# A decoder layer on eight cores: three more raw slots, early lower bounds, x's high parts first, and 53 unread products on TensorE

## The chip, the cores and the metric

The kernel runs on the 8 cores of one Trainium2 chip, without exchange between them. Each core computes 32 of the 256 prompt positions and has room for two sample sequences of 4 positions, 40 rows in all, and reads every weight itself. The metric is the device time in microseconds of the slowest core.

## The reference, cut to what matters

One layer, two token groups. A mixer is followed by a SwiGLU block:

```python
u = rms_norm(x, norm_g) @ w_in                       # 2048 x 5632, split into q f i g (HGRN2) and q k v (attention)
log_f = logaddexp(log_lb, log1p(-lb) + log_sigmoid(z))   # lb from lower_bounds, a softmax over the layers
oa, state = hgrn2_scan(silu(qa), log_f, (1 - lb) * sigmoid(-z), va, state)
oa = rms_norm(oa, gn) * silu(ga)
ob = sliding_window_attention(rms_norm(qb), rms_norm(kb), vb, sink, bias)
x = x + concat([oa, ob]) @ w_out                     # 2048 x 2048
h = rms_norm(x, norm_ffn)
x = x + (silu(h @ w_gate) * (h @ w_up)) @ w_down     # 2 x 2048 x 5632, 5632 x 2048
```

All data are fp32. The weights come to about 201 MB for each core.

## The kernel before, in words

**Slabs.** The weights are cut into 192 slabs of [128, 2048] fp32 (1 MB), and everything is ordered by them. Slabs 0 to 43 are w_in in the order `W_IN_ORDER`: f0, f1 (0 to 7), kv and qb0 in turn (8 to 15), i0 and qb1 in turn (16 to 23), i1 with two of qa0/qa1 after each (24 to 35; i1 ends with slab 33), g0, g1 (36 to 43). Slabs 44 to 59 are w_out, 60 to 147 w_gate and w_up, 148 to 191 w_down.

**What a slab goes through.** SP issues its load into one of five raw slots (`load`, L358), waiting for the low part of slab i-5. ScalarE copies it, rounded, into `wh` (`high`, L503). VectorE writes the rest, raw minus high, into `wl` (`low`, L789). TensorE multiplies the high and the low part with the stationary rows (L1155 and L1159 for the two x tiles of 128 columns; L1167/L1170, L1178/L1181 and L1190/L1193 for the 40 own rows), and counts the slab in `used`. `wh` and `wl` have three slots each, so ScalarE and VectorE wait for `used` of slab i-3. Products with fp32r operands take 512 columns each. The products of plain fp32 operands (attention, decay sums, states) are two instructions each.

**The order around it.** Each engine has a hand-written list: before slab i, `at(i)` on ScalarE, VectorE and POOL and `before(i)` on TensorE run the mixer's steps due there. Engines meet through semaphores alone, and each executes in order. So a step that waits holds up every slab behind it on its engine.

**The start.** x comes in 8 quarter tiles. For each, VectorE multiplies by the gains (L794), ScalarE rounds (`x_high`, L508), VectorE takes the rest (`x_low`, L801). For slabs 1 to 3 ScalarE does `high(i)` and then two `x_high`. `lower_bounds` go to `parts` by a POOL transfer (L414) that waits for x's second quarter tile. VectorE subtracts at slab 5, ScalarE takes the exponential at slab 6, VectorE makes 1-lb and the floored lb at slab 7 (L877 to L881), and POOL writes them to HBM (L435) and broadcasts them to 128 partitions (L438), behind its steps on x. The first user is the forget gate's chain on VectorE (L899) at slab 11.

**Slabs 32 to 54.** The attention scores, softmax, turned probabilities and values (before slabs 32, 37 and 40), ten decay level units (`level_sums` before slab 34+u, exponential on ScalarE at 35+u (L663), product on VectorE at 35+u (L987), `level_turned` 36+u, `level_products` 37+u, masks on VectorE 38+u), the first state (before 47), the output (before 49), its transposes (before 51) and the sum into x are woven between slabs.

**Regions.** `reg_x` (32 KB in each partition) holds x's high and low tiles until i1 is multiplied (slab 33), and then the mixer's output `mix` and the SwiGLU's `inner`.

## Time and profile before

| | us |
|---|---|
| median of 3 runs | 711.66 (706.98 to 725.0) |
| the profiled execution | 710.32 |
| its span, slowest core (7) | 708.5 |
| spans of the 8 cores | 701.0 to 708.5 |
| TensorE busy | 560.1 (79%) |
| VectorE busy | 561.1 (79%) |
| ScalarE busy | 468.1 (66%) |
| HBM traffic | 302 GB/s over the span |

The page of the profile shows one execution on the slowest core. Its slices tell in which part of the span an engine or the DMA was busy. The stretches give the same as numbers, with the granted TensorE clock (1.00 is 2.4 GHz, 0.50 is 1.2 GHz). In the timeline the bracket gives the idle time before an instruction and what ended it; several instructions alike stand in one row with their count (x4).

### The profile page before, as it was taken

The page shows a single profiled execution, that of the slowest core. Times are in us where ns is not written, and L with a number is a line of the kernel's source. Part 1 is how long each engine was busy: PE and PEld are TensorE (multiplying, and loading weights), DVE is VectorE, ACT ScalarE, POOL GpSimd, SP SyncE. Part 2 cuts the span into 40 slices and gives each one's busy share as a digit, 9 for nine tenths or more (in the row PEclk, how much of TensorE's full clock was granted, in tenths as well). Part 3 has the DMA queues.
Part 4 walks back from the last instruction along what each step waited for, and adds up shares of the span by engine and source line. Part 5 has one row for each costly group of instructions (what it writes and reads, how often), then busy time and mean ns, then how long its engine had stood idle before and what let it go on. Part 6 is the DMA issues. An engine that isn't in the chain of part 4 may idle for free.

```text
span 708.5 us, 6386 instructions; the slowest of 8 cores (701.0 to 708.5 us)
## 1 busy us (share of the span) xinstructions
PE 560.1 (79%) x2295; PEld 361.7 (51%) x2295; DVE 561.1 (79%) x440; ACT 468.1 (66%) x410; POOL 19.4 (3%) x34
## 2 busy tenths in 40 slices
PE   3999799999888897877897866767767768676675
PEld 2787466876555655544564533434434444343343
DVE  3754798786958968989897888887888878777778
ACT  3659576675849576786666576676767666656665
POOL 1201000000000000000000000000000000000000
PEclk9999899999968897999889899999999989999999
DMA  8999769987747769999999999999999999999993
GB/s 229 308 337 315 232 203 317 307 288 226 262 174 214 238 225 297 321 341 344 337 329 329 328 332 337 346 341 334 339 343 346 339 335 332 335 342 344 339 339 125
DMA packets 34503, 213.39 MB, mean 301 GB/s; under 512 B 5773, under 2 KB 6477, under 8 KB 9976
## 3 DMA queue, kind: packets, MB, share of 16 engines
q1 hardware_dynamic: 32744, 207.23, 87.8%
q0 software_dynamic: 1728, 5.76, 3.0%
q8 instruction: 18, 0.29, 0.2%
q14 instruction: 13, 0.11, 0.1%
HBM read 210.97 MB, written 2.90 MB: 302 GB/s over the span
## 4 chain that ended last, share of the span: by engine, by line
DMA 39%; DVE 24%; PE 20%; ACT 9%; issue 7%; SPq 1%; POOL 0%; DVEq 0%; ACTq 0%
DMA raw<-in_weights 35%; DVE wl L789 18%; ACT wh L503 7%; PE bank L1155 5%; PE bank L1170 3%; PE bank L1159 3%; DMA reg_h<-lb_rows 2%; PE bank L1167 1%; PE bank L1193 1%; PE bank L1219 1%; DMA lb_rows<-parts 1%; PE bank L1181 1%; DVE reg_s L1062 1%; PE bank L1178 1%; PE bank L1343 1%
## 5 line engine op out<-in xcount | busy, mean ns | idle before, releaser
L789 DVE TENSOR_TENSOR wl<-raw,wh 128x2048 fp32r<-128x2048 f32 x192 | 438.3, 2290 | 102.4 <-ACT wh L503 98.1
L503 ACT ACTIVATE wh<-raw 128x2048 fp32r<-128x2048 f32 x191 | 364.8, 1914 | 155.4 <-DMA raw<-in_weights 130.0
L1170 PE MATMUL bank<-wl,own_s 128*104 128x512 f32 x448 | 137.2, 430 | 76.3 <-DVE wl L789 75.6
L1170 PEld LDWEIGHTS bank<-wl,own_s 128*104 128x104 f32 x448 | 73.7, 180 | 136.2 <-DVE wl L789 115.8
L1167 PE MATMUL bank<-wh,own_s 128*104 128x512 f32 x448 | 134.7, 425 | 2.6 <-ACT wh L503 2.2
L1167 PEld LDWEIGHTS bank<-wh,own_s 128*104 128x104 f32 x448 | 76.4, 179 | 37.2 <-ACT wh L503 8.5
L1155 PE MATMUL bank<-wh,reg_x 128*128 128x512 f32 (+1 forms) x320 | 81.9, 410 | 12.8 <-ACT wh L496 10.3
L1155 PEld LDWEIGHTS bank<-wh,reg_x 128*128 128x128 f32 (+1 forms) x320 | 60.2, 190 | 31.1 <-ACT wh L496 10.3
L1181 PE MATMUL bank<-wl,reg_x 128*104 128x512 f32 x176 | 53.1, 426 | 28.3 <-DVE wl L789 28.2
L1178 PE MATMUL bank<-wh,reg_x 128*104 128x512 f32 x176 | 50.9, 412 | 6.1 <-DVE ga L807 5.8
L1181 PEld LDWEIGHTS bank<-wl,reg_x 128*104 128x104 f32 x176 | 28.2, 176 | 51.2 <-DVE wl L789 43.9
L1159 PE MATMUL bank<-wl,reg_x 128*128 128x512 f32 (+1 forms) x160 | 39.7, 390 | 0.0
L1178 PEld LDWEIGHTS bank<-wh,reg_x 128*104 128x104 f32 x176 | 28.8, 174 | 20.1 <-DVE ga L807 6.2
L1159 PEld LDWEIGHTS bank<-wl,reg_x 128*128 128x128 f32 (+1 forms) x160 | 28.9, 181 | 7.7
L1193 PE MATMUL bank<-wl,reg_x 128*104 128x512 f32 x64 | 19.1, 422 | 9.3 <-DVE wl L789 9.2
L1190 PE MATMUL bank<-wh,reg_x 128*104 128x512 f32 x64 | 19.5, 429 | 2.8 <-DVE reg_x L1046 2.8
L1193 PEld LDWEIGHTS bank<-wl,reg_x 128*104 128x104 f32 x64 | 10.5, 177 | 17.2 <-DVE wl L789 14.1
L516 ACT ACTIVATE parts<-bank 40x512 f32<-40x512 f32 x28 | 16.5, 589 | 2.6 <-PE bank L1170 2.2
L663 ACT ACTIVATE qb<-bank 104x512 f32<-104x512 f32 x10 | 6.0, 600 | 15.1 <-PE bank L1239 15.0
L1190 PEld LDWEIGHTS bank<-wh,reg_x 128*104 128x104 f32 x64 | 11.1, 183 | 8.4 <-DVE reg_x L1046 3.5
L987 DVE TENSOR_TENSOR reg_h<-qa,qb 104x512 f32<-104x512 f32 x10 | 6.9, 686 | 7.5 <-PE bank L1309 4.3
L807 DVE TENSOR_TENSOR ga<-bank,parts 40x512 f32<-40x512 f32 x13 | 8.8, 677 | 0.1
(269 smaller groups left out, 359.3 us busy)
## 6 DMA issues: line engine op xcount, KB each, us to landing
raw<-in_weights SPq DMA_DIRECT2D x191, 1024.0 KB, 11.1
reg_h<-in_x_a SPq DMA_DIRECT2D x4, 256.0 KB, 9.6
raw<-in_weights SPq DMA_DIRECT2D x4, 256.0 KB, 8.5
reg_h<-in_x_b SPq DMA_DIRECT2D x4, 256.0 KB, 10.4
reg_s<-in_state_in POOLq DMA_DIRECT2D x2, 512.0 KB, 6.3
sample_state<-reg_s POOLq DMA_DIRECT2D x2, 512.0 KB, 10.3
qa<-in_n_a SPq DMA_DIRECT2D x1, 512.0 KB, 20.3
qb<-in_n_a SPq DMA_DIRECT2D x1, 512.0 KB, 22.1
```

Source lines behind the costliest of these rows:

```text
L503: nc.scalar.activation(wh[:, i % WH, :], raw[:, i % RAW, :], ACT.Copy).then_inc(high_done, 1)
L516: nc.scalar.activation(parts[0:OWN, n % 2, :], bank[b][LOW:STAT, :], ACT.Copy).then_inc(s["lo_done"], 1)
L789: tt(wl[:, i % WL, :], raw[:, i % RAW, :], wh[:, i % WH, :].bitcast(F32), ALU.subtract).then_inc(low_done, 1)
L807: ins = tt(to, bank[b][0:OWN, :], parts[0:OWN, n % 2, :], ALU.add)
L1155: mm(out[t], x[t][:, 4 * q + k, rows[t]], hi[:, k, :], start=(q == 0 and k == 0 and x is xh), stop=False)
L1159: ins = mm(out[t], xh[t][:, 4 * q + k, rows[t]], lo[:, k, :], start=False, stop=(q == 3 and k == 3))
L1167: mm(bank[b][0:STAT, :], own_s[:, slot[4 * q + k], :], hi[:, k, :], start=(q == 0 and k == 0), stop=False)
L1170: ins = mm(bank[b][0:STAT, :], own_s[:, slot[4 * q + k], :], lo[:, k, :], start=False, stop=(q == 3 and k == 3))
L1178: mm(bank[n][0:STAT, :], stat, hi[:, n, :], start=first, stop=False)
L1181: ins = mm(bank[n][0:STAT, :], stat, lo[:, n, :], start=False, stop=False)
L1190: mm(bank[n][0:STAT, :], stat[:, 4 * half + k, :], hi[:, k, :], start=False, stop=False)
L1193: ins = mm(bank[n][0:STAT, :], stat[:, 4 * half + k, :], lo[:, k, :], start=False, stop=(half == 1 and k == 3))
```

## The change

It consists of these parts.

- **Three more raw slots**, `raw_more`, laid over the first 24 KB of `reg_x`. They are used from slab 39 (`MORE_FROM`, after a wait for i1's last product) to slab 68 (`MORE_TO` is 69). A table made ahead gives each slab its slot and the slab that it waits for: i-8 for slabs 42 to 70, i-5 from slab 71 on. `mix` moves behind the new slots. The clearing of the unused columns is split: `mix` at slab 37 as before, `inner` on POOL once the low part of slab 68 is done.
- **Early lower bounds.** POOL issues their load at once; VectorE waits for it ahead of its first slab, ScalarE takes the exponential ahead of slab 0, VectorE's five operations stand between x's first two quarter tiles, the write to HBM follows, and the broadcasts go out after x's last low part. Two constants are loaded after x's sixth quarter tile instead of the second.
- **x's high parts first.** For slabs 1 to 3 ScalarE does the two `x_high` ahead of `high(i)`.
- **Dry products.** 36 products of a cleared region of `own_s` go to bank 7 before slab 0. POOL's and ScalarE's later writes to `own_s` wait for them.
- **53 unread products** of 64 x 512 go to rows 0 to 63 of bank 5 or 7, ahead of everything else before slabs 39 (8), 40 (4), 42 (3), 44 (8), 47 (6), 50 (4), 51 (8) and 52 (12).
- **VectorE's steps.** The gate product of qa's second half moves from slab 40 to 39, its diagonal (two operations) from 40 to 41, `k_til` from 44 to 45, `k_hat` from 44 to 47.
- **kv** is summed in bank 6 instead of 0 and no longer waits for the forget gate's first sigmoids.

```diff
+DRY_RUNS = 36
+KEEP_BUSY = {39: (8, 5), 40: (4, 5), 42: (3, 5), 44: (8, 5), 47: (6, 5), 50: (4, 7), 51: (8, 7), 52: (12, 7)}
+MORE, MORE_FROM, MORE_TO = 3, end("i1") + RAW, S_FFN + 9
+def raw_slots():
+    free, slots, before, count, uses = [], [], [], [], {}
+    for i in range(N_SLABS):
+        if i < RAW:
+            free.append((i, None))
+        if i == MORE_FROM:
+            free[0:0] = [(RAW + n, None) for n in range(MORE)]
+        slot, last = free.pop(0)
+        while slot >= RAW and i >= MORE_TO:
+            slot, last = free.pop(0)
...
-TILES = {"f0": (0, 1), "f1": (2, 3), "kv": (0, 5), "i0": (4, 2), "i1": (0, 5)}
+TILES = {"f0": (0, 1), "f1": (2, 3), "kv": (6, 5), "i0": (4, 2), "i1": (0, 5)}
...
-                if i >= RAW:
-                    sp.wait_ge(low_done, i - RAW + 1)
-                sp.dma_start(raw[:, i % RAW, :], weights[i]).then_inc(raw_in[i % RAW], 16)
+                if RAW_BEFORE[i] is not None:
+                    sp.wait_ge(low_done, RAW_BEFORE[i] + 1)
+                if i == MORE_FROM:
+                    sp.wait_ge(s["used"], end("i1"))
+                sp.dma_start(raw_of(i), weights[i]).then_inc(raw_in[RAW_SLOT[i]], 16)
...
-            pool.wait_ge(x_in[1], 16)
             pool.dma_start(lbs[:, 0, :], bass.AP(lower_d.tensor, 0, [[P, 8], [1, P]])).then_inc(s["lower_in"], 16)
...
+            pool.wait_ge(s["lb_small"], 1)
+            pool.dma_start(bass.AP(lb_rows.tensor, 0, [[P, 8], [1024, 2], [1, P]]), lbs[:, 0:2, :]).then_inc(s["lb_out"], 16)
+            pool.wait_ge(x_in[5], 16)
...
             pool.wait_ge(s["xl_done"], 8)
+            pool.wait_ge(s["lb_out"], 16)
+            for n, to in enumerate((one_lb, floor_lb)):
+                pool.dma_start(to, bass.AP(lb_rows.tensor, 1024 * n, [[0, P], [1, 1024]])).then_inc(s["lb_in"], 16)
+            pool.wait_ge(s["dry_done"], 1)
...
+                if i == MORE_TO:
+                    pool.wait_ge(low_done, MORE_TO)
+                    nc.gpsimd.memset(inner[:, :, OWN:LOW].bitcast(F32), 0.0).then_inc(s["x_zero"], 1)
...
+            act.wait_ge(s["lb_sub"], 1)
+            nc.scalar.activation(lbs[:, 0, :], lbs[:, 0, :], ACT.Exp).then_inc(s["lb_exp"], 1)
             for i in range(N_SLABS):
                 if i:
                     at(i)
-                    high(i)
                     if i < 4:
                         x_high(2 * i)
                         x_high(2 * i + 1)
+                    high(i)
...
-                if i == 44:
+                if i == 45:
                     dve.wait_ge(s["mixl_done"], 1)
                     nc.vector.scalar_tensor_tensor(out=k_til[0], in0=ka[0], scalar=const[:, C_PREV:C_PREV + 1], in1=w_end[0],
                                                    op0=ALU.mult, op1=ALU.mult).then_inc(s["k_til_done"], 1)
+                if i == 47:
                     dve.wait_ge(s["k_til_done"], 1)
                     tt(k_hat[0:OWN], w_end[0][0:OWN], ka[0][0:OWN], ALU.mult).then_inc(s["k_hat_done"], 1)
...
+            nc.vector.memset(dry.bitcast(F32), 0.0).then_inc(s["dry_set"], 1)
             nc.vector.memset(krs[:, :, :], 1.0)
+            dve.wait_ge(s["lower_in"], 16)
+            tt(lbs[:, 0, :], lbs[:, 0, :], lbs[:, 0, :], ALU.subtract).then_inc(s["lb_sub"], 1)
...
+            def dry_runs():
+                pe.wait_ge(s["dry_set"], 1)
+                for n in range(DRY_RUNS):
+                    ins = mm(bank[7][:, :], dry[:, 0:P], dry, start=True, stop=True)
+                ins.then_inc(s["dry_done"], 1)
...
+            def keep_busy(n, b):
+                for _ in range(n):
+                    mm(bank[b][0:LOW, :], sums01[:, 0:LOW], sums01[:, 0:BLK], start=True, stop=True)
             def before(i):
+                if i in KEEP_BUSY:
+                    keep_busy(*KEEP_BUSY[i])
...
                     if name == "kv" and q == 0:
-                        pe.wait_ge(s["z_sig"], 2)
                         pe.wait_ge(s["line_copied"], 2)
```

## Rows read from the trace of the kernel before

**Rows 1.** The page's 40 slices, 17.7 us each: GB/s moved.

```profile
GB/s 229 308 337 315 232 203 317 307 288 226 262 174 214 238 225 297 321 341 344 337 329 329 328 332 337 346 341 334 339 343 346 339 335 332 335 342 344 339 339 125
```

**Rows 2.** Stretches: us, busy us and count by engine, granted clock, DMA share, GB/s.

```profile
275.00:325.00 50.00, 39.61 (x159) 24.35 (x157) 47.44 (x40) 39.05 (x39) 0.00 (x0) 0.97 0.98 330
325.00:700.00 375.00, 275.13 (x1046) 164.52 (x1044) 307.51 (x199) 250.84 (x164) 2.68 (x3) 0.96 0.99 335
```

**Rows 3.** Timeline, 316 to 334 us: start, us, instruction, idle time before and its releaser.

```profile
320.92 4.48 DVE L789 TENSOR_TENSOR wl<-raw,wh 128x2048 fp32r<-128x2048 f32 x2
...
324.27 1.92 ACT L503 ACTIVATE wh<-raw 128x2048 fp32r<-128x2048 f32 x1 [1.66 <-DMA raw<-in_weights]
...
332.79 1.91 ACT L503 ACTIVATE wh<-raw 128x2048 fp32r<-128x2048 f32 x1 [0.38 <-DMA raw<-in_weights]
```

**Rows 4.** Spans and mean granted clock of two cores.

```profile
core 0: 706.8 us, clock 0.952
...
core 7: 708.5 us, clock 0.944
```

**Rows 5.** Chain that ended last: start, us, what.

```profile
27.66 3.93 PE bank L1155 x16
```

**Rows 6.** Timeline, 9 to 53 us, and the page's issue of the lower bounds.

```profile
10.32 1.22 PE L1155 MATMUL bank<-wh,reg_x 128*128 128x512 f32 x2 [10.32 <-ACT wh L496]
...
12.49 6.17 PE L1155 MATMUL bank<-wh,reg_x 128*128 128x512 f32 x14 [0.95 <-DVE reg_x L801]
...
16.59 1.91 ACT L503 ACTIVATE wh<-raw 128x2048 fp32r<-128x2048 f32 x1 [3.31 <-DMA raw<-in_weights]
...
18.41 0.62 ACT L508 ACTIVATE reg_x<-reg_s 128x512 fp32r<-128x512 f32 x1
...
49.69 0.93 DVE L877 RECIPROCAL parts<-parts 8x128 f32<-8x128 f32 x1
...
parts<-in_lower POOLq DMA_DIRECT2D x1, 4.0 KB, 5.8
```

**Rows 7.** Timeline, 70 to 83 us.

```profile
75.21 1.22 DVE L899 TENSOR_TENSOR reg_h<-reg_h,reg_l 128x1024 f32<-128x1024 f32 x1 [4.78 <-DMA reg_h<-lb_rows]
...
81.55 2.03 PE L1170 MATMUL bank<-wl,own_s 128*104 128x512 f32 x4 [5.23 <-DVE wl L789]
```

**Rows 8.** Stretches of 82 to 248 us, columns as in rows 2.

```profile
82.00:101.00 19.00, 18.90 (x73) 12.11 (x71) 18.86 (x14) 12.74 (x12) 0.00 (x0) 0.88 0.71 207
101.00:165.00 64.00, 64.00 (x272) 47.67 (x272) 51.18 (x47) 46.79 (x44) 1.75 (x3) 1.00 0.91 292
225.00:248.00 23.00, 18.57 (x110) 13.68 (x107) 22.46 (x23) 15.29 (x16) 0.55 (x1) 0.85 0.73 245
```

**Rows 9.** Line L358 from 200 to 240 us: seven issues of slabs.

```profile
DMA to landing us min/median/max: 4.8/5.0/7.7
```

**Rows 10.** The same stretch and the same low part in cores 7 and 1.

```profile
199.00:217.00 18.00, 17.45 (x58) 11.17 (x56) 12.14 (x13) 7.28 (x15) 2.04 (x3) 0.53 0.44 149
...
199.00:217.00 18.00, 16.95 (x95) 11.39 (x95) 16.17 (x18) 11.81 (x26) 2.04 (x3) 0.91 0.57 197
...
215.27 2.29 DVE L789 TENSOR_TENSOR wl<-raw,wh 128x2048 fp32r<-128x2048 f32 x1 [0.83 <-ACT wh L503]
...
210.68 2.29 DVE L789 TENSOR_TENSOR wl<-raw,wh 128x2048 fp32r<-128x2048 f32 x1 [0.86 <-ACT wh L503]
```

**Rows 11.** Timeline at the idle places of slabs 39, 44 and 52.

```profile
197.20 0.48 PE L1239 MATMUL bank<-own_lf,sums 128*104 128x512 f32 x1 [1.76 <-ACT qb L663]
...
228.53 1.22 DVE L927 TENSOR_TENSOR reg_l<-reg_l,reg_h 40x1024 f32<-40x1024 f32 x1
...
231.21 0.73 PE L1321 MATMUL bank<-lv_t 128*40 128x40 f32 x8 [2.33 <-DVE kv_b L1009]
...
269.32 2.04 PE L1190 MATMUL bank<-wh,reg_x 128*104 128x512 f32 x4 [2.77 <-DVE reg_x L1046]
...
273.16 1.92 ACT L503 ACTIVATE wh<-raw 128x2048 fp32r<-128x2048 f32 x1 [4.60 <-PE bank L1193]
```

More of the change, by code:

```diff
@@ L114 @@
 UNITS = 2 * len(LEVELS)
+DRY_RUNS = 36
[11 more added lines that the diff above has]
+            slot, last = free.pop(0)
+        slots.append(slot)
+        before.append(last)
+        uses[slot] = uses.get(slot, 0) + (i > 0)
+        count.append(uses[slot])
+        free.append((slot, i))
+    return slots, before, count
+RAW_SLOT, RAW_BEFORE, RAW_COUNT = raw_slots()
 DECAY = ((0, 5), (3, 6))
-TILES = {"f0": (0, 1), "f1": (2, 3), "kv": (0, 5), "i0": (4, 2), "i1": (0, 5)}
+TILES = {"f0": (0, 1), "f1": (2, 3), "kv": (6, 5), "i0": (4, 2), "i1": (0, 5)}
 OWN_BANK = {"qb0": 7, "qb1": 1, "qa0": 7, "qa1": 1, "g0": 0, "g1": 6}
@@ L213, in layer_kernel, with raw_of @@
         raw = sb("raw", [P, RAW, SLAB])
+        def raw_of(i):
+            slot = RAW_SLOT[i]
+            return raw[:, slot, :] if slot < RAW else raw_more[:, slot - RAW, :]
         wh = sb("wh", [P, WH, SLAB], F32R)
         wl = sb("wl", [P, WL, SLAB], F32R)
+        with nc.sbuf_tensor("raw_more", [P, MORE, SLAB], F32) as raw_more:
+            pass
         reg_x = sb("reg_x", [P, 4 * D], F32R)
@@ L259, in layer_kernel @@
         va = [reg_h[:, 2, :], reg_h[:, 5, :]]
-        mix = reg_x[:, NF * STAT:(NF + KD) * STAT].rearrange("p (k t) -> p k t", k=KD)
+        mix = reg_x[:, MORE * SLAB:MORE * SLAB + KD * STAT].rearrange("p (k t) -> p k t", k=KD)
+        dry = own_s[:, :, :].rearrange("p k t -> p (k t)")[:, 0:BLK]
         x_raw = [[reg_h[:, 3 * t + q // 2, 512 * (q % 2):512 * (q % 2) + 512] for q in range(4)] for t in range(2)]
@@ L321, in layer_kernel @@
             ss2_done ms2_done rt2_done rstd2 gsig gs_done inner_done inner_t inh_done inl_done y_done y_sent
-            pool_outs seq_dve seq_act seq_pool""".split()
+            dry_set dry_done pool_outs seq_dve seq_act seq_pool""".split()
         s = {n: ctx.enter_context(nc.semaphore(n)) for n in names}
-        raw_in = [ctx.enter_context(nc.semaphore(f"raw_in{i}")) for i in range(RAW)]
+        raw_in = [ctx.enter_context(nc.semaphore(f"raw_in{i}")) for i in range(RAW + MORE)]
         first_in = [ctx.enter_context(nc.semaphore(f"first_in{k}")) for k in range(PIECES)]
@@ L432, in _ @@
             nc.gpsimd.memset(s_bias, NEG).then_inc(s["bias_set"], 1)
-            pool.wait_ge(s["lb_small"], 1)
-            pool.dma_start(bass.AP(lb_rows.tensor, 0, [[P, 8], [1024, 2], [1, P]]), lbs[:, 0:2, :]).then_inc(s["lb_out"], 16)
-            pool.wait_ge(s["lb_out"], 16)
-            for n, to in enumerate((one_lb, floor_lb)):
-                pool.dma_start(to, bass.AP(lb_rows.tensor, 1024 * n, [[0, P], [1, 1024]])).then_inc(s["lb_in"], 16)
             pool.wait_ge(s["ssq_done"], 1)
@@ L558, in at @@
                     act.wait_ge(s["used"], end("kv"))
-                    nc.scalar.activation(kv_a[:, :], bank[0][:, :], ACT.Copy, scale=rs[:, 0:1]).then_inc(s["kv_done"], 1)
+                    nc.scalar.activation(kv_a[:, :], bank[6][:, :], ACT.Copy, scale=rs[:, 0:1]).then_inc(s["kv_done"], 1)
                     nc.scalar.activation(kv_b[0:B_KEYS, :], bank[5][0:B_KEYS, :], ACT.Copy, scale=rs[0:B_KEYS, 2:3])\
@@ L871, in at @@
                         x_low(2 * i + t)
[L872 to L881 removed]
+                        if i == 0 and t == 0:
+                            lower_bounds()
                 if i == 8:
```

42 lines of the change are left out of this document (20 added, 22 removed).

## Prediction

> **What bounds the kernel now.** I read the slices first, then the stretches, the waits of the slab work, and last the timeline where the bound changes hands. The kernel streams 192 slabs of weights of 1 MB. In the slices [rows 1] the rate stays near 335 GB/s from the 18th slice on and swings between 174 and 321 in the ten before it. By stretches [rows 2] the 16 DMA engines are busy 0.98 and 0.99 of the time from 275 us on, at 330 and 335 GB/s. A slab (1.049 MB) then takes about 3.15 us, against 1.9 us for its split on ScalarE and 2.2 us for its low part on VectorE [rows 3]. So the last 390 us are set by the stream. They get shorter only if the stream gets there earlier. In the first 300 us the stream is fed late instead: slab i is issued when VectorE has finished slab i-5, and VectorE, ScalarE and TensorE pass work to each other there.
>
> The place where it changes hands is slabs 70 to 75 [rows 3]. VectorE works without a gap on the low parts of slabs 70 and 71 from 320.92 us (4.48 us for both, so slab 70 ends near 323.2). ScalarE has just begun to wait for DMA, 1.66 us before slab 72. Slab 75, issued when slab 70's low part is done, is picked up by ScalarE at 332.79, after a wait of 0.38 us for its landing. That is 9.6 us after its issue.
>
> The end therefore moves by what the low part of slab 70 moves, plus what a deeper queue takes out of those 9.6 us. All sums are against the profiled execution: 710.3 us with a span of 708.5 (1.8 us lie around it). It stands 1.3 us under the median of 711.66 and 3.3 over the lowest run; I carry its differences over as they are. Of the cores I use two spans [rows 4]: 7 is the slowest (708.5), 0 stands at 706.8.
>
> **Start: 36 dry products, x's high parts first.** Slab 0's first products run at 6.17 us for 14, 0.44 us each [rows 6], the lower level of 1.2 GHz; in the chain [rows 5] 16 products of slab 2 take 3.93 us, 0.24 us each, the upper level of 2.4 GHz. [...] What follows is an order on ScalarE: the weights of slab 1 are split at 16.59, and only then x's high part, at 18.41; slab 2's products start at 27.66 for the same reason. The swap hands TensorE its x 1.9 us sooner but its weights 1.2 us later, so it can't give more than about 2. Against it stands the lower bounds' load at the head of VectorE's and ScalarE's queues. It took 5.8 us to land [rows 6]; issued near 0.8 it lands near 6.6. Everything of both engines is queued behind it, first x's gains, yet TensorE waits for the first weights' split until 10.32 in any case. The five small operations after it, of which the longest takes 0.93 us and the others a quarter of that each (1.9 us in all, estimated), then push x's second tile by about 1 us. I take a gain of **1.0**, between -1 and 2.5.
>
> **Lower bounds.** VectorE idles 4.78 us at 75.21 for the broadcast that ends the chain of small transfers, and TensorE 5.23 us at 81.55 for VectorE [rows 7]. The transfers now leave near 9 and 33 us instead of 52 and 58, so this stall goes. What is late next is VectorE itself, which is busy 18.86 of the 19 us to 101; it starts all of that 4.8 us earlier, and TensorE, busy 64.00 of the 64 us to 165, passes it on [rows 8]. SP's bias transfers (7 for each of slabs 17 to 20) wait for the bias line, which now has no broadcasts ahead of it on POOL's queue; they shift along. POOL's queue order changes nowhere else that someone waits for: clearing own_s now also waits for the dry products, which end well before x's last low part that it waits for anyway. I take **4.8**; 3.5 if half of the next stall shows up, 6 if TensorE's low clock at 83 us goes too. Moving kv to bank 6 removes a wait that the broadcast chain leaves under 0.5 us: nothing, covered by slab 7's products.
>
> **Three more slots.** From slab 39 on a slab is issued at the low part of slab i-8, so the stream may run 3 more slabs ahead, 3 x 3.18 = 9.5 us at 330 GB/s. SP's new wait at slab 39 (all of i1 multiplied) ends by 177.9 us, before the 178.6 at which that issue stood, and queues nothing behind it for longer. But slabs 71 and later are back at i-5, and VectorE is not ahead: slab 75 can't be issued before slab 70 is done, and where the queue was nearly empty a slab landed 4.8 us after issue at best [rows 9]. Of 9.6 us 4.8 remain. So **4.8**, between 0 (the landing stays as slow as now) and 9.5 (the whole lead). The clearing of the inner region is split in two, the second part on POOL after slab 68's low part, five slabs before ScalarE writes there: nothing.
>
> **53 unread products and the moved VectorE steps.** From 199 to 217 us core 7 has a granted clock of 0.53 and core 1 of 0.91, for the same instructions [rows 10]. Core 7's low part of slab 41 starts at 215.27, core 1's at 210.68: the low clock costs 4.6 us there. The products stand where TensorE idles: 1.76 us at 197.20 before slab 39, 2.33 us at 231.21 (slab 44), 2.77 us at 269.32 (slab 52) [rows 11]. If they hold the clock up, core 7 gains 4.6 us; but the time is that of the slowest core, and core 0, with no such loss, stands only 1.7 us lower. Hence **1.7**, between 0 and 4.6. In the last stretch slab 52 pays the low clock (2.04 us for 4 products) and ScalarE waits 4.60 us for it at 273.16 [rows 11]. At the upper level slab 52 is about 1.7 us shorter. Against this, 8 products stand ahead of the output's transposes and 6 ahead of the first state, about 1.4 us each if the engine isn't idle. VectorE's moves (k_til one slab later, k_hat, 1.22 us at 228.53, three) free TensorE for 2.33 us at slab 44, but VectorE is busy 22.46 of the 23 us from 225 [rows 8], so they only re-deal its work; POOL's load of x waits for k_hat some 5 us more and has 35 us to spare. I take **1.5**, between -2 and 3.
>
> The Trainium skill ("TensorE: Matmul & The Clock Gate", in its part on the warmup mystery) says that the moment at which the clock rises changes from run to run. The trace agrees so far that cores with one program differ, 0.53 against 0.91 in [rows 10]. By that rule the slowest core may still fall, and the last two terms would be 0 instead of 3.2; the third rival carries that.
>
> Sum: 1.0 + 4.8 + 4.8 + 1.7 + 1.5 = 13.8; 710.3 - 13.8 = **696.5 us**.
>
> **The rivals.** (1) The slots add nothing. With the stream full a slab needs 9 to 11 us to land, and the lead of 9.5 us is given back at slabs 71 to 75, where three slots vanish. For it: VectorE is the bound at slab 70 and gains nothing from slots. Against it: the queue is then nearly empty, as in [rows 9]. Time: 710.3 - 9.0 = 701.3.
> (2) The whole lead comes through, and the clock stays up in all eight cores: 1.0 + 4.8 + 9.5 + 1.7 + 3.0 = 20, so 690.3. For it: ScalarE's first long DMA waits stand just behind slab 70, so that the compute side has a little to give once fed early. Against it: the gapless VectorE row.
> (3) The clock is up in some cores only, and the products stand in line. Then 1.7 and 1.5 are gone, and of 53 x 0.24 = 12.7 us some 2 show beyond the idle 6.9 us of the three gaps: 701.7 us.
> (4) Slower than before: the clock does not answer at all. The dry products take 36 x 0.44 = 15.8 us and end at 17.0, 6.7 after TensorE's present first product; the 53 take 23.3 us, of which 6.9 lie in gaps, so 16.4 stand in line. 710.3 + 6.7 + 16.4 - 4.8 - 4.8 = 723.8. It decides if the granted clock stays at the lower level through 200 to 275 us although the products run. Against it: in the chain the clock is up by 27 us after less work than that.
>
> **Chances.** Forecast 0.43 (its own spread 692 to 701), (1) 0.17, (2) 0.20, (3) 0.15, (4) 0.05. The likeliest case is the forecast. The range of 688 to 706 takes in (1), (2), (3) and the bounds of the single terms, and leaves out (4) and the tails. Two per cent of 711.66 is 14.2 us, about what a measurement can tell; the line runs at 697.4, through the forecast. Faster by more: 0.6 of the forecast and all of (2), 0.47 with a sliver of the rest. Slower by more: 0.03, half of (4). Within: 0.50.
>
> **What would show it.** VectorE has no idle time for lb_rows near 70 us, and the low part of slab 17, now ending at 104.5, ends near 98.7. The granted clock is near 1 from 199 to 217 us in the slowest core too. Slab 75 is picked up about 5 us after slab 70's low part, not 9.6. From there slabs come at 3.15 us as before. I am wrong if this last gap is unchanged (first rival), if it closes because slab 70 itself comes earlier than the terms say (second), or if TensorE shows products standing while ScalarE or VectorE waits for it (third and fourth).

## The result, and the profile after

The changed kernel takes **713.54 us** (median of 16 runs, 710.92 to 729.89), the kernel before 709.19 in the 16 runs made beside it (706.98 to 726.58). The ratio is **1.0058, with a 95% interval of 1.0040 to 1.0077**: 4.1 us slower, between 2.8 and 5.5. The forecast of 696.5 us and its range of 688 to 706 both miss, and so does the sign. (In some executions of a kernel the cores of one die show a lower granted clock and the time is some 2% longer: ratios and mean spans leave these runs out, and the two traces that fell into one, `rows_late` and `mid_no_more`, are read only up to slab 17.)

| changed kernel | us |
|---|---|
| the profiled execution | 716.57 |
| its span, slowest core (7) | 714.8 |
| spans of the 8 cores | 698.0 to 714.8 |
| TensorE / VectorE / ScalarE busy | 571.6 / 563.2 / 468.9 |

The page's slices, 17.9 us each, to be laid beside [rows 1]:

```profile
PEclk9899999999998899999999999999999989999997
...
GB/s 119 295 280 327 261 243 205 331 324 294 242 356 232 210 301 217 312 248 292 331 322 335 338 325 338 338 350 335 332 336 344 342 342 326 339 349 344 341 340 110
```

The first slice moved 119 GB/s where it had moved 229. From the 20th slice on the rate is that of before. So something is lost in the first 18 us. The timeline of core 7 shows it (SPq is SyncE's queue of issues; a row of several issues runs from its first to its last):

```profile
6.88 0.65 SPq L385 DMA_DIRECT2D reg_h<-in_x_b  x1
...
15.95 0.33 SPq L393 DMA_DIRECT2D raw<-in_weights  x1
16.32 0.43 SPq L385 DMA_DIRECT2D reg_h<-in_x_a  x1
...
22.70 1.91 ACT L542 ACTIVATE wh<-raw 128x2048 fp32r<-128x2048 f32 x1 [4.90 <-DMA raw<-in_weights]
...
24.75 1.62 PE L1207 MATMUL bank<-wh,reg_x 128*128 128x512 f32 x3 [6.57 <-ACT wh L542]
...
26.96 6.33 SPq L393 DMA_DIRECT2D raw<-in_weights  x3
```

SP issues nothing from 7.5 to 15.95 us. The issue at 15.95 is slab 1's, which left at 6.64 us before. It stands right behind the low part of slab 0 (13.63 to 15.92 us), x's later quarters stand behind it, and slab 3 waits in the same way until 26.96. The cause is in the table that the change puts in place of "slab i-5". `raw_slots` puts **one** slot into the free list at each of the first five slabs, but each slab also takes one and gives it back. So slab 1 takes slot 0, which slab 0 has just given back, and must wait for slab 0's low part. Slab 3 waits for slab 1's, 5 for 2's, 7 for 3's, and only from slab 9 on does a slab wait for the one five before it. Slabs 2, 4, 6 and 8 wait for no low part of their own, but stand behind the others in SP's queue. All eight cores show it: slab 1 is issued at 15.1 to 16.6 us, against 5.1 to 7.3 before.

What it did to TensorE's clock, and what the stall of [rows 7] and the stretch of [rows 10] became, in core 7:

```profile
10.00:21.00 11.00, 8.18 (x37) 6.42 (x35) 6.18 (x7) 4.06 (x7) 0.56 (x1) 1.00 0.52 184
21.00:28.00 7.00, 3.25 (x8) 2.60 (x9) 3.36 (x3) 2.34 (x2) 1.11 (x2) 0.51 0.92 264
...
199.00:217.00 18.00, 15.73 (x80) 9.84 (x79) 13.28 (x16) 11.18 (x14) 0.20 (x1) 0.96 0.96 332
...
83.25 1.22 DVE L939 TENSOR_TENSOR reg_h<-reg_h,reg_l 128x1024 f32<-128x1024 f32 x1
...
110.07 2.29 DVE L829 TENSOR_TENSOR wl<-raw,wh 128x2048 fp32r<-128x2048 f32 x1
```

The DMA share of 10 to 21 us is 0.52, and TensorE, without slab 1, falls to the lower clock (0.51). The first user of the lower bounds starts at 83.25 without a wait: that stall is gone. The low part of slab 17 ends at 112.36, where the prediction asked for 98.7. From 199 to 217 us the clock is 0.96 in place of 0.53, yet from the low part of slab 33 to that of slab 70 core 7 takes 148.5 us, and took 149.0 (145.8 and 146.0 in the mean of the cores).

### The profile page after: what moved, and what is told of

Same layout as the page of the kernel before. It is cut to its first block, busy times and chain, and to the rows that moved or that the text cites. A ratio compares the mean times of both kernels' runs of the same rounds, so it can differ in the third digit from the quotient of the medians.

```text
span 714.8 us, 6569 instructions; the slowest of 8 cores (698.0 to 714.8 us)
## 1 busy us (share of the span) xinstructions
PE 571.6 (80%) x2384; PEld 371.3 (52%) x2384; DVE 563.2 (79%) x441; ACT 468.9 (66%) x410; POOL 18.5 (3%) x35
## 4 chain that ended last, share of the span: by engine, by line
DMA 32%; PE 22%; DVE 20%; ACT 10%; issue 6%; DVEq 0%; ACTq 0%
DMA raw<-in_weights 32%; DVE wl L829 16%; ACT wh L542 8%; PE bank L1222 4%; PE bank L1207 4%; PE bank L1219 2%; PE bank L1211 2%; PE bank L1245 2%; PE bank L1242 1%; PE bank L1233 1%; PE bank L1230 1%; PE bank L1271 1%; DVE reg_s L1104 1%; PE bank L1395 0%; PE bank L1453 0%
## 5 line engine op out<-in xcount | busy, mean ns | idle before, releaser
L829 DVE TENSOR_TENSOR wl<-raw,wh 128x2048 fp32r<-128x2048 f32 x180 | 412.2, 2295 | 115.5 <-ACT wh L542 111.6
L542 ACT ACTIVATE wh<-raw 128x2048 fp32r<-128x2048 f32 x179 | 341.7, 1914 | 155.1 <-DMA raw<-in_weights 141.5
L1222 PE MATMUL bank<-wl,own_s 128*104 128x512 f32 x448 | 133.5, 421 | 78.3 <-DVE wl L829 77.6
L1222 PEld LDWEIGHTS bank<-wl,own_s 128*104 128x104 f32 x448 | 71.1, 174 | 136.9 <-DVE wl L829 118.1
L1219 PE MATMUL bank<-wh,own_s 128*104 128x512 f32 x448 | 130.7, 415 | 1.7 <-ACT wh L542 1.5
L1219 PEld LDWEIGHTS bank<-wh,own_s 128*104 128x104 f32 x448 | 74.2, 174 | 34.9 <-ACT wh L542 6.6
L1207 PE MATMUL bank<-wh,reg_x 128*128 128x512 f32 (+1 forms) x320 | 80.0, 404 | 9.0 <-ACT wh L542 9.0
L1233 PE MATMUL bank<-wl,reg_x 128*104 128x512 f32 x176 | 53.3, 426 | 28.0 <-DVE wl L829 27.9
L1233 PEld LDWEIGHTS bank<-wl,reg_x 128*104 128x104 f32 x176 | 28.7, 177 | 50.4 <-DVE wl L829 42.4
L829 DVE TENSOR_TENSOR wl<-raw_more,wh 128x2048 fp32r<-128x2048 f32 x12 | 27.3, 2284 | 5.1 <-ACT wh L542 5.0
L542 ACT ACTIVATE wh<-raw_more 128x2048 fp32r<-128x2048 f32 x12 | 22.7, 1907 | 3.2 <-PE bank L1245 3.2
L701 ACT ACTIVATE qb<-bank 104x512 f32<-104x512 f32 x10 | 6.0, 603 | 13.5 <-PE bank L1291 13.5
```

The lines of the kernel that those rows point to most:

```text
L542: nc.scalar.activation(wh[:, i % WH, :], raw_of(i), ACT.Copy).then_inc(high_done, 1)
L829: tt(wl[:, i % WL, :], raw_of(i), wh[:, i % WH, :].bitcast(F32), ALU.subtract).then_inc(low_done, 1)
L1207: mm(out[t], x[t][:, 4 * q + k, rows[t]], hi[:, k, :], start=(q == 0 and k == 0 and x is xh), stop=False)
L1219: mm(bank[b][0:STAT, :], own_s[:, slot[4 * q + k], :], hi[:, k, :], start=(q == 0 and k == 0), stop=False)
L1222: ins = mm(bank[b][0:STAT, :], own_s[:, slot[4 * q + k], :], lo[:, k, :], start=False, stop=(q == 3 and k == 3))
L1233: ins = mm(bank[n][0:STAT, :], stat, lo[:, n, :], start=False, stop=False)
```

## The experiments

All times are ratios to the kernel before. Kernels of one group ran beside each other and beside the kernel before on one chip; groups 2 to 5 ran on four different chips. Beside the slowest core, which sets the time, I use a steadier number: the mean span of the eight cores, less that of the kernel before in the same group. (For the first group the spans of the kernel before are not on record.) The columns of slabs give the end of the low part, or the time from one slab's to another's, a mean over the eight cores of the one profiled execution; the kernel before has its trace from the first group. Two warnings on small differences. The kernel before itself has mean spans of 701.0 to 704.0 us in the groups 2 to 5, so traces of different groups can be 3 us apart at the end without any change of the kernel. And kernels of one group that are the same up to slab 39 differ by up to 1.1 us at slabs 10 and 17 (`fix_table`, `fix_no_more`, `fix_no_products`: 74.6, 75.5, 75.7 and 103.7, 104.6, 104.7).

| kernel | group | ratio (95%) | mean span, us | slab 2 | 10 | 17 | 52 to 60 | 70 to 80 |
|---|---|---|---|---|---|---|---|---|
| before | 1 | 1 | 0 | 30.3 | 72.3 | 104.7 | 26.2 | 29.1 |
| changed | 1 | 1.0058 (1.0040 to 1.0077) | | 32.0 | 80.5 | 109.5 | 24.8 | 27.9 |
| fix_table | 2 | 0.9981 (0.9960 to 1.0002) | -1.1 | 27.4 | 74.6 | 103.7 | 24.8 | 27.7 |
| before_with_table | 2 | 1.0108 (1.0078 to 1.0137) | +5.7 | 32.9 | 77.0 | 110.1 | 26.3 | 28.7 |
| fix_no_more | 2 | 0.9995 (0.9980 to 1.0010) | 0.0 | 27.8 | 75.5 | 104.6 | 24.8 | 28.9 |
| fix_no_products | 2 | 1.0024 (1.0006 to 1.0042) | -0.6 | 27.6 | 75.7 | 104.7 | 26.2 | 27.9 |
| rows_mid | 3 | 0.9923 (0.9892 to 0.9954) | -5.8 | 27.5 | 70.0 | 99.6 | 24.8 | 27.4 |
| rows_late | 3 | 0.9959 (0.9909 to 1.0010) | -2.3 | 27.3 | 69.8 | 102.7 | | |
| rows_mid_no_dry | 3 | 0.9917 (0.9892 to 0.9942) | -5.9 | 27.7 | 71.2 | 100.3 | 24.8 | 27.4 |
| before_rows_mid | 3 | 0.9966 (0.9934 to 0.9999) | -2.5 | 29.9 | 71.3 | 100.7 | 26.2 | 28.3 |
| mid_no_more | 4 | 0.9994 (0.9951 to 1.0036) | -2.2 | 27.7 | 70.8 | 100.8 | | |
| mid_late_products | 4 | 0.9940 (0.9916 to 0.9964) | -5.4 | 27.5 | 70.9 | 100.2 | 24.8 | 27.5 |
| mid_x_order | 4 | 0.9934 (0.9913 to 0.9954) | -4.8 | 27.9 | 71.4 | 101.3 | 24.8 | 27.6 |
| mid_moves_undone | 4 | 0.9914 (0.9881 to 0.9946) | -4.4 | 27.8 | 71.3 | 100.8 | 24.8 | 27.5 |
| before_tables_late | 5 | 1.0001 (0.9983 to 1.0018) | -0.3 | 27.3 | 69.9 | 102.4 | 26.2 | 28.4 |
| mid_tables_early | 5 | 0.9907 (0.9887 to 0.9927) | -5.9 | 28.3 | 70.5 | 99.6 | 24.8 | 27.5 |
| mid_no_more_again | 5 | 0.9944 (0.9923 to 0.9965) | -3.3 | 27.6 | 70.8 | 100.0 | 24.8 | 28.6 |

### The slot table: mended, and put alone into the kernel before

```diff
-    free, slots, before, count, uses = [], [], [], [], {}
+    free, slots, before, count, uses = [(n, None) for n in range(RAW)], [], [], [], {}
     for i in range(N_SLABS):
-        if i < RAW:
-            free.append((i, None))
```

> The changed kernel with the free list of the slot table filled with all five slots ahead of the loop, so that slabs 1 to 4 wait for nothing and slab i from 5 on waits for the low part of slab i-5, as before; all else stays. Theory 1 (the table's first waits cost the start: slab 1 was issued at 15.95 us in place of 6.64, and slab 10's low part ended 12.9 us late): the low part of slab 17 ends near 99.5 us (104.5 before, 112.4 after), slab 70's near 317 (323.2 and 330.3), and the time is 12 to 14 us below the changed kernel's, near 700 us, a ratio to the kernel before of 0.985. Theory 2 (the products, the clock or the earlier bounds cost it, and the first waits are covered by the later stall): less than 3 us below the changed kernel, and slab 70's low part still near 328 or later.

`before_with_table` has the faulty table for five slots in the kernel before (`RAW_BEFORE`, `RAW_SLOT` and `RAW_COUNT` in `load`, `high` and `low`), and nothing else.

> The kernel before with the changed kernel's slot table put in its place for five slots, and nothing else of the change: slab 1 waits for the low part of slab 0, slab 3 for slab 1's, 5 for 2's, 7 for 3's, and from slab 9 on slab i for i-5's. Theory 1: 8 to 12 us slower than the kernel before (717 to 721 us; the low part of slab 10 ends near 83 us in place of 70.4), a little less if the stall on the lower bounds at 75 us takes up part of it, since VectorE comes to it later while the bounds land where they did. Theory 2: within 2 us of the kernel before.

Measured: the table alone makes the kernel before 1.08% slower, 7.7 us (5.5 to 9.7 by the interval, 5.7 by the mean span), around the lower end of the 8 to 12 that I expected. It doesn't do so by way of a slab 10 near 83 us: that ends at 74.3 in core 7, and at 77.0 in the mean of the cores, 4.7 us late. Mending the table takes 5.4 us off the changed kernel (1.0058 less 0.9981, by 709; the two intervals together allow 3.5 to 7.4). The two rows of `before_with_table` that answer to those above, slab 1's issue and its pick-up:

```profile
15.26 0.33 SPq L374 DMA_DIRECT2D raw<-in_weights  x1
...
20.81 1.91 ACT L519 ACTIVATE wh<-raw 128x2048 fp32r<-128x2048 f32 x1 [7.90 <-DMA raw<-in_weights]
```

So the sign of the result is the table's: without the fault the changed kernel is no slower than the kernel before. But theory 1 asked for 12 to 14 us, with slab 17's low part at 99.5 in core 7, and got 5.4 and 104.4. By the means of the cores the mended kernel is 2.9 us ahead of the kernel before at slab 2, 1.4 ahead at slab 5 (38.9 and 40.3), and 2.3 behind at slab 10. It is faster at the start and then loses more than it had gained. Something else of the change was eating it.

### Where the early bounds' gain went

The timeline of `fix_table`, core 7, and the stretch of 10 to 70 us:

```profile
31.27 0.56 POOL L466 DMA_DIRECT2D reg_l<-lb_rows  x1
...
46.84 1.92 ACT L540 ACTIVATE wh<-raw 128x2048 fp32r<-128x2048 f32 x1 [2.64 <-DMA raw<-in_weights]
...
53.03 1.92 ACT L540 ACTIVATE wh<-raw 128x2048 fp32r<-128x2048 f32 x1 [2.20 <-DMA raw<-in_weights]
...
58.31 1.91 ACT L540 ACTIVATE wh<-raw 128x2048 fp32r<-128x2048 f32 x1 [1.29 <-DMA raw<-in_weights]
...
75.33 1.22 DVE L937 TENSOR_TENSOR reg_h<-reg_h,reg_l 128x1024 f32<-128x1024 f32 x1
...
10.00:70.00 60.00, 55.15 (x234) 42.52 (x233) 31.18 (x30) 34.63 (x42) 8.16 (x15) 0.97 1.00 320
```

The last column but one of the stretch is the DMA share: 1.00 for 60 us, at 320 GB/s. In this stretch any byte that goes out earlier pushes another one back. ScalarE picks up slabs 6, 7 and 8 at the moment they land (46.84, 53.03, 58.31; before they landed at 41.48, 47.86 and 52.66 and were picked up at 45.55, 49.43 and 53.32), while slabs 9 to 12 lie landed for 2.9 to 5.7 us. The two copies of the lower bounds are 512 KB each: together one slab, 3.3 us at that rate. Issued at 31.27, they share the DMA engines with slabs 6 to 8 (6 and 7 have been issued at 21.88 and 27.88 and are still to land, 8 follows at 33.88). Issued near 54 us, they would share them with slabs that have time to spare. The Trainium skill ("DMA: Bandwidth & Descriptors", the section on queues, rings and completion order) says that a DMA engine takes turns between the queues that have work. The trace agrees so far that from 31.5 to 43 us SyncE's queue took 70% of the DMA engines' time and POOL's 28%; POOL's two copies, issued at 31.27 and 31.82, landed at 43.23 and 46.99.

`rows_mid` has the mended table and this; `rows_late` has 9 in place of 8:

```diff
             pool.wait_ge(s["xl_done"], 8)
-            pool.wait_ge(s["lb_out"], 16)
-            for n, to in enumerate((one_lb, floor_lb)):
-                pool.dma_start(to, ...)
...
             nc.gpsimd.memset(s_bias, NEG).then_inc(s["bias_set"], 1)
+            pool.wait_ge(low_done, 8)
+            pool.wait_ge(s["lb_out"], 16)
+            for n, to in enumerate((one_lb, floor_lb)):
+                pool.dma_start(to, ...)
             pool.wait_ge(s["ssq_done"], 1)
```

> The mended table, and the two copies of the lower bounds to all partitions (512 KB each) issued behind the low part of slab 7 (near 54 us) in place of 31.3 us; all else stays. Theory A (the 1 MB of them stands in a queue that is full from 10 to 70 us, so it takes one slab's time, 3.2 us, from slabs 6 to 8, which are picked up as they land: slab 6 landed at 46.8 us against 41.5 before, slab 10's low part ended 2.3 us later than before though slab 2's ended 2.9 us earlier): slab 6 lands near 43 us, slab 10's low part ends 3 to 4 us earlier (mean of the cores near 71 in place of 74.6), the copies land near 68 to 70 us, VectorE waits at most 1 us for them near 71 us, and slab 17's low part ends near 100.5 in the mean (103.7 in the mended kernel, 104.7 before): 2 to 3.5 us faster than the mended kernel, 705.5 us. Rival B (the landings of slabs 6 to 8 are late for another reason, such as x's order or the small tables in the same queue): slab 10's low part within 1 us of 74.6 and no gain.

> As the one before it, but with the copies issued behind the low part of slab 8, near 58 us, where the kernel before issued them (58.4 us). Theory A: slab 10's low part ends near 71 us, but VectorE waits 3 to 5 us for the copies (16 us from issue to landing, as before), so slab 17's low part ends 2 to 3.5 us later than with the copies at 54 us, and the time is within 1 us of the mended kernel's: the stall has only changed its place. Rival B: no difference to the copies at 54 us but the wait itself.

`before_rows_mid` is the kernel before with the bounds' small steps one slab earlier (exponential at slab 5, the five operations at slab 6) and POOL's copies behind the same `low_done` of 8.

> The kernel before with one thing alone: the small work of the lower bounds one slab earlier, so that their copies to all partitions are issued behind the low part of slab 7 (near 54.5 us in place of 58.4). Theory A: they land 3 to 4 us earlier, the wait of VectorE near 75 us (4.8 us in core 7, 2.3 to 3.3 in others) goes to under 1, slabs 9 to 12 have 5 us to spare and hide the transfer: slab 17's low part ends 2.3 to 4 us earlier, and the time is 2.5 to 4 us below the kernel before (ratio 0.995). Rival: the wait is for the queue as a whole (slabs 10 to 13 then land late), and the ratio is within 0.001 of 1.

Timeline of `rows_mid`, core 7:

```profile
43.06 1.90 ACT L541 ACTIVATE wh<-raw 128x2048 fp32r<-128x2048 f32 x1
...
53.48 1.92 ACT L541 ACTIVATE wh<-raw 128x2048 fp32r<-128x2048 f32 x1 [0.44 <-DMA raw<-in_weights]
53.59 0.56 POOL L473 DMA_DIRECT2D reg_l<-lb_rows  x1 [22.08 <-DVE wl L828]
...
70.51 1.22 DVE L938 TENSOR_TENSOR reg_h<-reg_h,reg_l 128x1024 f32<-128x1024 f32 x1
```

Of `rows_late`, core 0:

```profile
56.28 0.56 POOL L473 DMA_DIRECT2D reg_l<-lb_rows  x1 [24.71 <-DVE wl L828]
...
71.93 1.23 DVE L938 TENSOR_TENSOR reg_h<-reg_h,reg_l 128x1024 f32<-128x1024 f32 x1 [3.08 <-DMA reg_h<-lb_rows]
```

Of `before_rows_mid`, core 7:

```profile
54.33 0.57 POOL L439 DMA_DIRECT2D reg_l<-lb_rows  x1 [11.37 <-DVE wl L790]
...
71.98 1.23 DVE L900 TENSOR_TENSOR reg_h<-reg_h,reg_l 128x1024 f32<-128x1024 f32 x1 [0.42 <-DMA reg_h<-lb_rows]
```

Issued at 53.59, the copies cost little: slab 6 is picked up at 43.06 in place of 46.84, slab 8 at 53.48 in place of 58.31, and VectorE doesn't wait for the bounds at 70.51 in core 7 (over the cores 0 to 1.52 us, 0.3 in the mean). Slab 12 is now picked up as it lands, after a wait of 1.20 us. The mean low part of slab 17 ends at 99.6. The time falls by 0.58% of 709, 4.1 us (4.7 in the mean span), where 2 to 3.5 were expected; the intervals of the two ratios, taken on two chips, together allow 1.5 to 6.8. The kernel then runs at **702.14 us, 0.9923 of the kernel before**. Theory A holds and rival B falls. Issued one slab later, the wait comes back with 3.08 us in core 0 (2.6 to 4.4 over the cores, 3.4 in the mean), and slab 17 ends 3.1 us later; the time of this one rests on two runs, and its expected "within 1 us of the mended kernel" can't be told from 2 us faster. And the kernel before gains 0.34% (2.4 us) from the move alone, its wait of 4.78 us [rows 7] down to 0.42: the lower end of what I expected, and its interval (0.9934 to 0.9999) only just leaves out zero.

### The start: dry products, x's order, two tables

`rows_mid_no_dry` sets `DRY_RUNS = 1`; `mid_x_order` puts `high(i)` ahead of the two `x_high` again; both otherwise are `rows_mid`.

> The kernel with the copies at 54 us and with one unread product ahead of slab 0 in place of 36. Theory: the 36 buy the upper clock for slab 0 (its products end near 18.1 us in place of 20.5), but the slabs are picked up as they land from slab 4 on, so slab 2's low part ends 1 to 2.5 us later without them and slab 10's less than 1 us later: 0 to 1 us slower. Rival: all of the start's gain (2.9 us at slab 2) is theirs and is kept to the end: 2 to 3 us slower.

> The same kernel with the order on ScalarE as before: the split of the weights of slabs 1 to 3 first, x's high parts behind it. Theory (one unread product in place of 36 changed nothing, so the start's gain is this order's: slab 2's low part at 27.5 us in place of 30.3): slab 2's low part ends near 30 us, slab 5's near 40.2 and slab 10's near 71.3 in the mean, so 1 us slower or a little less. Rival (slabs 6 to 8 are picked up as they land in any case, and the start's gain ends there): no change in slab 10's low part and in the time.

Neither takes the start's gain away, against both expectations (1 to 2.5 us later at slab 2 without the dry products, near 30 us with the old order). Slab 2's low part ends at 27.7 and 27.9 us, where it ended at 27.5 with both and at 30.3 in the kernel before. The times are those of `rows_mid` within their intervals. The dry products do what they are for. `rows_mid`, then `rows_mid_no_dry`:

```profile
11.48 3.79 PE L1206 MATMUL bank<-wh,reg_x 128*128 128x512 f32 x16
```

```profile
12.79 5.94 PE L1206 MATMUL bank<-wh,reg_x 128*128 128x512 f32 x14 [1.11 <-DVE reg_x L840]
```

Slab 0's products take 0.24 us each behind them and 0.42 without. But slab 1's data come near 16 us and TensorE then waits anyway. What carried the start, if neither does? The traces of both kernels differ from the kernel before in one more thing: the two tables for the sums (226 and 292 KB), which the change puts behind x's sixth quarter.

```diff
+            pool.wait_ge(x_in[5], 16)
             pool.dma_start(first, c_first).then_inc(s["first_c"], 16)
             pool.dma_start(sums_f, c_sums).then_inc(s["sums_in"], 16)
```

> The kernel before with one wait more on POOL: the two tables for the sums (226 and 292 KB) are issued behind x's sixth quarter, near 19 us, as in the changed kernel, and not at 12.4 us. Theory C (they stood ahead of slab 2 in the queue, 0.52 MB or 1.6 us; slab 2 then landed at 23.82 us and was picked up at once): slab 2 lands 1.5 to 2.5 us earlier and its low part ends near 28 us in place of 30.3 in the mean of the cores; slab 10's low part 1 us earlier or less, since the same bytes stand in the queue later; the stall on the lower bounds takes up what is left, since the copies come from small steps on VectorE that move along: the time within 1 us of the kernel before, 0.3 us faster. Rival (the unread products or the lower bounds' early place carry the start): slab 2's low part within 0.5 us of 30.3.

> The kernel with the mended table and the copies at 54 us, with the two tables for the sums issued near 12 us again, as in the kernel before. Theory C: slab 2 lands near 23.8 us; x's high parts now stand ahead of it on ScalarE, so its low part ends 1 to 1.5 us later (near 28.8 us in the mean), slab 10's less than 0.5 us later, and the time is within 1 us of the 702 to 705 us of its relatives. Rival (order and products alone carry the start): slab 2's low part within 0.3 us of 27.5.

The timeline of `before_tables_late`, core 7, slab 2 picked up as it lands:

```profile
17.62 0.58 POOL L419 DMA_DIRECT2D parts<-in_c_first  x1 [8.21 <-DMA reg_h<-in_x_b]
...
20.62 1.92 ACT L504 ACTIVATE wh<-raw 128x2048 fp32r<-128x2048 f32 x1 [2.00 <-DMA raw<-in_weights]
```

That one wait alone brings slab 2 in at 20.6 us in place of 23.8 and its low part to 27.3, the whole gain of the start: theory C. The expectation for slab 10 (1 us earlier or less) missed: it ends 2.4 us earlier. At the end the move is worth nothing that shows, though (1.0001, 0.9983 to 1.0018). The wait for the lower bounds doesn't take it: that is 3.35 us in the mean of the cores and was 3.18. By the traces the gain isn't lost at all: slab 17 ends 2.2 us earlier than in the kernel before, slab 80 2.4 us (347.1 and 349.5). But the trace of the kernel before is from another group, and between groups the kernel before differs by as much. So where the gain goes, or whether the two traces show one beyond slab 2, stays open. Put back early in the mended kernel, the tables cost 0.8 us at slab 2 (x's order covers part of it), nothing at slab 17, and nothing in time. Order and tables each do most of the work of the other.

### The three slots

`fix_no_more` takes from `fix_table`, and `mid_no_more` from `rows_mid`, the two lines that put slots 5 to 7 into the list.

> The mended table without the three more slots: from slab 5 to the end slab i is issued behind the low part of slab i-5. Told against the mended kernel. Theory 1 (the slots carry the lead over the shift between the stages: slab 75 is picked up 6.4 us behind its issue in the changed kernel, 9.6 before): 3 to 5 us slower than the mended kernel, with that gap back near 9.6. Rival: 0 to 1 us, if the queue's total data sets the end and the lead is given back.

> The kernel with the mended table and the copies of the lower bounds at 54 us, without the three more slots. Theory (the slots bring slabs 69 to 75 in some 10 us before ScalarE picks them up, but slab 80 is issued behind VectorE's low part of slab 75, and VectorE's own work for slabs 71 to 75 takes 12.2 us; without slots it took 13.8): 1 to 2 us slower, from the low part of slab 70 to that of slab 80 29 us in place of 27.7 in the mean of the cores. Rival (the prediction's term): 4.8 us slower.

> The kernel with the copies at 54 us and without the three more slots, a second time. Theory (VectorE's own work for slabs 71 to 75 is what the slots run into): 1 to 2 us slower than with the slots (ratio to the kernel before 0.994), 29 us from the low part of slab 70 to that of slab 80. Rival (the prediction's term): 4.8 us slower, a ratio of 0.999.

`mid_no_more` has an interval too wide to tell anything. The other two say: without the slots 0.9995 against 0.9981, and 0.9944 against 0.9923 (another group), so **1.0 and 1.5 us**; by mean spans 1.1 and 2.5. The intervals allow -0.8 to 2.8 and -1.2 to 4.1. So the prediction's 4.8 is out, and so are the 3 to 5 us that theory 1 asked of `fix_no_more`. That the slots give something at all shows in the traces alone: slabs 70 to 80 take 1.2 and 1.1 us longer without them. (The 6.4 us in that expectation is slab 75's landing behind its issue; it was picked up 7.93 us behind it.) Core 7 of `mid_no_more_again`, and of `rows_mid`:

```profile
315.05 1.92 ACT L539 ACTIVATE wh<-raw 128x2048 fp32r<-128x2048 f32 x1 [1.70 <-DMA raw<-in_weights]
...
317.67 1.92 ACT L539 ACTIVATE wh<-raw 128x2048 fp32r<-128x2048 f32 x1 [0.70 <-DMA raw<-in_weights]
...
324.60 1.91 ACT L539 ACTIVATE wh<-raw 128x2048 fp32r<-128x2048 f32 x1 [1.21 <-DMA raw<-in_weights]
```

```profile
315.43 8.88 DVE L828 TENSOR_TENSOR wl<-raw,wh 128x2048 fp32r<-128x2048 f32 x4
...
319.03 1.91 ACT L541 ACTIVATE wh<-raw 128x2048 fp32r<-128x2048 f32 x1 [2.11 <-PE bank L1221]
...
325.64 3.90 ACT L541 ACTIVATE wh<-raw 128x2048 fp32r<-128x2048 f32 x2
...
330.66 1.92 ACT L541 ACTIVATE wh<-raw 128x2048 fp32r<-128x2048 f32 x1 [1.12 <-DMA raw<-in_weights]
```

Without slots ScalarE waits for DMA at each slab from 71 to 75, 0.47 to 1.70 us (the rows are slabs 72, 73 and 75). With them slabs 69 to 75 have landed some 10 down to 2 us before they are taken, ScalarE waits for TensorE instead (at slab 73), and VectorE does the low parts of slabs 70 to 73 without a gap (four in 8.88 us from 315.43). The first wait for DMA over 0.1 us is at slab 77. But slab 80 may only be issued when VectorE is through with slab 75, and the time from slab 70's low part to 75's is 12.15 or 12.16 us in each of the eight cores of all nine kernels with slots. In the mean it took 13.5 before, and 13.3 and 13.6 without the slots. So earlier landings give nothing more here: slab 75 is picked up 7.93 us behind slab 70's low part (9.24 before, in the mean), and the lead is spent.

### The unread products and VectorE's moves

`fix_no_products` is `fix_table` with an empty `KEEP_BUSY`; `mid_late_products` is `rows_mid` with those of slabs 50 to 52 alone; `mid_moves_undone` is `rows_mid` with VectorE's steps at slabs 40 and 44 again.

> The mended table without the 53 unread products in slabs 39 to 52. Told against the mended kernel. Theory 1 (from the low part of slab 33 to that of slab 70 the changed kernel took 148.5 us and the kernel before 149.0, so the higher clock bought next to nothing): within 1.5 us. Rival of the prediction (the clock is worth 1.7 us and up to 4.6): 1.7 to 4.6 us slower without them. Second rival (the products stand in line): up to 3 us faster without them.

> The same kernel with slots and with only the 24 unread products of slabs 50 to 52, those of slabs 39 to 47 (29) left out. Theory (slabs 52 to 60 took 24.8 us in every kernel with products and 26.2 in every one without; slabs 38 to 52 took 69 to 71 us with or without them): slabs 52 to 60 stay at 24.8, and the time is within 1 us. Rival (the higher clock of 199 to 217 us is worth what the prediction said): 1.7 us or more slower, in slabs 38 to 52.

> The same kernel with VectorE's steps back where they stood before (k_til and k_hat at slab 44, the second silu and q times k at slab 40). Theory (they only re-deal VectorE's work): within 1 us, slabs 38 to 52 within 1.5 us of 70.2 in the mean. Rival (the moves carried the half of the prediction's last term): 1 to 3 us slower.

Without products the kernel is 0.43% slower, 3.0 us, in the slowest core (1.1 to 5.0), but only 0.4 us in the mean span; theory 1, within 1.5 us, fails by the first number and holds by the second. In the traces one place is certain: from slab 52 to slab 60 every kernel with products takes 24.8 us and every one without 26.2 to 26.3. That is 1.4 us, and the 24 products of slabs 50 to 52 suffice for it. The changed kernel, core 7:

```profile
274.84 2.92 PE L1453 MATMUL bank<-sums 128*64 128x512 f32 x12
278.03 1.18 PE L1242 MATMUL bank<-wh,reg_x 128*104 128x512 f32 x4 [0.27 <-DVE reg_x L1088]
```

The twelve products fill the gap of 2.77 us ahead of slab 52, whose four products then take 1.18 us in place of 2.04 [rows 11]. The products do hold the clock up. Core 7's rise to 0.96 in the changed kernel doesn't show it alone, since the work there stands some 8 us later and core 7 of `fix_no_products` has 0.95 without any. The mean of the eight cores over 199 to 217 us does: 0.91 in `fix_table` and 0.70 in `fix_no_products`. The latter's cores 0 and 7:

```profile
199.00:217.00 18.00, 17.65 (x62) 11.34 (x61) 11.58 (x12) 7.10 (x16) 2.05 (x3) 0.54 0.75 224
...
199.00:217.00 18.00, 16.34 (x96) 11.43 (x97) 15.81 (x22) 11.78 (x24) 2.04 (x3) 0.95 0.84 250
```

Ahead of slab 52 this clock gives no time in the end: slabs 38 to 52 took 69.1 to 71.0 us (mean of the cores) in the five kernels without products and 69.2 to 70.9 in those with them. The 29 products of slabs 39 to 47 are worth 0.3 us by mean spans; 0.9923 and 0.9940 have intervals that overlap. VectorE's moves are worth nothing that shows, as expected, but that ratio rests on two runs.

## Why the prediction was wrong, step by step

**The step that turned the sign** is not a term of the sum but what stood beneath all of it, in the first part: "slab i is issued when VectorE has finished slab i-5". I carried this rule over to the changed kernel for all slabs ahead of the new slots, and never worked the new table out for the first eight. SP's queue was followed at slab 39 and at slab 71 and not at slab 1, where the change passes through too. The table alone costs 7.7 us in the kernel before and 5.4 us here, which the intervals don't tell apart. No rival held it: the one "slower than before" was about the clock, which did answer.

**Lower bounds, 4.8.** "The transfers now leave near 9 and 33 us ... so this stall goes": it went. "What is late next is VectorE itself": that is where the step failed. Late next are the landings of slabs 6 to 8. The step asked what waits for the copies and not what their 1 MB pushes back in a queue that is full from 10 to 70 us. In the mended kernel the stall's gain (slabs 10 to 14 took 19.9 us in place of 23.2) is cancelled by slabs 5 to 10 (35.7 in place of 32.0). Issued near 54 us the same copies give 4.1 to 4.7 us more than at 31. The 4.78 that I took was core 7's, too: over the cores the wait ran from 0.25 to 5.94 us, 3.2 in the mean, and removing it alone (`before_rows_mid`) gave 2.4.

**Start, 1.0.** The gain at slab 2 was 2.9 us and not 1.0, and the reason I gave, clock and order, was not needed: the two tables moved out of slab 2's way do it alone. The description of the change names them; the sum passes over them. What the start is worth at the end stays below what these runs can tell. For the dry products no run shows a share in the term: slab 0's products do run at the upper clock behind them, but with one in place of 36 the ratio is 0.9917, against 0.9923.

**Three slots, 4.8.** Mechanism right, size wrong: 1.0 to 1.5 us (up to 2.5 by mean spans). I took the best landing seen, 4.8 us [rows 9], as the floor under issue and pick-up. The landing wasn't far off (slab 75 landed 6.46 us behind its issue in core 7 of the changed kernel and 5.56 in `rows_mid`), but the floor is the work of ScalarE, TensorE and VectorE on the slabs between, 7.93 us. The first rival (slots add nothing) lies nearer to the runs than the forecast does.

**Products 1.7 and last stretch 1.5.** Together 3.2; measured 3.0 us in the slowest core, 0.4 in the mean span. The clock in the stretch of [rows 10] rose as forecast. But what I priced there, 4.6 us from core 7 against core 1, is not to be found in slabs 38 to 52. What shows is the 1.4 us of slabs 52 to 60, part of the second term. That the sum fits is luck. The caution that I had drawn from the Trainium skill ("TensorE: Matmul & The Clock Gate", the warmup part), that the clock might stay down in some core, was not what emptied the term: the clock rose and the time didn't follow.

**The terms laid together.** The changed kernel is 4.1 us slower: 5.4 for the table, less 1.3 for all the rest. With both faults mended (`rows_mid`) it is 5.5 us faster (0.9923), where 13.8 were forecast. Of these the bounds give about 2.4 (by `before_rows_mid`), the slots 1.0 to 1.5, and the products with the last stretch from the 1.4 of the traces to 3.0; nothing is seen of the start.

**The test points.** Slab 17 at 98.7: 112.4, and 99.6 in the mean once both faults are mended. The clock near 1 from 199 to 217: 0.96, right, though one core's number proves little (see above). Slab 75 picked up at about 5 us: 7.93, wrong. Slabs of 3.15 us afterwards: unchanged, right.

Open is where the 3 us that slab 2 gains from the tables' move are given back. Open is why the unread products are worth 3.0 us by the slowest core and 0.4 by the mean; the intervals of both ratios together allow 1 to 5. Open too is what the dry products would be worth with slab 1's data at hand. Moving kv to bank 6 and splitting the clearing, each forecast as nothing, were not run by themselves.

## What to carry to other kernels

When a rule (slab i waits for i-5) is replaced by a table that code fills, write out its first ten entries by hand and lay them beside the rule, on the queue that uses them. Before a transfer is moved forward, look at the DMA share of the stretch that it moves into: where that was 1.00 here, its bytes were taken from the slabs that are picked up at landing, and the right place was behind the last such slab and one landing time ahead of the need (here 16 us). The gap between issue and use is no reserve as long as the engines between are busy for all of it.
